# Routing, norm rows and the mixer stage of a two-block transformer kernel: reordered and cut into smaller pieces

## What was changed

In the routing the pair sums are 80 instead of 256 for each head: rows 0 and 1 with 16 columns, 2 and 3 with 8, 4 to 7 with 4, and 8 to 15 with 2. A new function turns the packed position into the two ranks, and the choice of expert numbers is made for each half of the heads as soon as its sums are done. Eight chunks of norm weights are multiplied between the query blocks, and the blocks use three PSUM banks instead of four. ScalarE's copy in `peer_weights` runs over the same elements with the token innermost, and its first cast for the next stage moves up by one group.

The gain rows and the first modulation rows of the tails are loaded within the expert stages before them. The tails use them from there, and the multiplication by the gain is a step of its own (`scaled`) which comes after the next `add`. `l0_moe_out` makes its first `add` ahead of its waits.

In the mixer stage VectorE makes the second half's ReLUs and weights ahead of the sums, TensorE makes `so` in two parts with `ret_scores(1)` between them, ScalarE copies in another order and has a small square root ahead of the squares. GpSimd leaves the barriers after its last stage.

```diff
@@ peer_route
+        NCAND = 5 * TOPK
+        cand = arena(11776, PH, NCAND)
@@ pe_pq
+            for n in range(NPH):
+                ring_wait(e, first_q + n // 4)
+                if n >= 3:
+                    pq_ac.wait(e, ("q", n - 3))
...
+                if after_q(n):
+                    scores(after_q(n))
+                if n >= KC:
+                    vectors(n - KC)
+            scores(ss_names[-NT:])
+            pq_ac.wait(e, ss_names[-1])
+            for m in range(KC, NG0 * KC):
+                vectors(m)
@@ dve_pq
+            def candidates(h0):
+                hs = slice(h0, h0 + HH)
+                for t in range(NT):
+                    for at, i0, i1, w in ((0, 0, 2, 16), (32, 2, 4, 8), (48, 4, 8, 4), (64, 8, 16, 2)):
+                        out = cand[:, HH * t:HH * t + HH, at:at + (i1 - i0) * w].rearrange("p h (i j) -> p h i j", j=w)
+                        ins = V.tensor_tensor(out, bc(V1h[:, t, hs, 0, i0:i1], 3, w), bc(V1h[:, t, hs, 1, 0:w], 2, i1 - i0), ALU.add)
+                c(ins)
+                th = [(t, h) for t in range(NT) for h in range(HH)]
+                top16([cand[:, HH * t + h, :] for t, h in th], ...)
+            def ranks(h0):
...
+                V.tensor_copy(U1f[:, :, 2 * h0:2 * h0 + PH, :], Uu[:, :, 2 * h0:2 * h0 + PH, :])
+                V.tensor_scalar(low, p, TOPK - 1, None, ALU.bitwise_and)
+                c(V.tensor_scalar(sh, p, 4, None, ALU.logical_shift_right))
+                V.tensor_tensor(wide, p, low, ALU.subtract)
+                c(V.tensor_scalar(sh, sh, 1.0, 0.0, ALU.subtract, ALU.max))
+                c(V.scalar_tensor_tensor(wide, wide, float(TOPK), low, ALU.min, ALU.add))
+                c(V.tensor_tensor(wide, wide, sh, ALU.logical_shift_left))
+                V.tensor_scalar(partu[:, 0, :, hs, :], wide, 4, None, ALU.logical_shift_right)
+                c(V.tensor_scalar(rest, wide, TOPK - 1, None, ALU.bitwise_and))
+                c(V.tensor_tensor(partu[:, 1, :, hs, :], rest, sh, ALU.logical_shift_right))
+                for a in range(2):
+                    ins = V.tensor_copy(partf[:, a, :, hs, :], partu[:, a, :, hs, :])
+                c(ins)
+            def pick(h0):     # for 2 t and 2 a: compare, product, reduction over 4 heads x 16 x 16
...
+                candidates((hi - PH) // 2)
+                ranks((hi - PH) // 2)
+                pick((hi - PH) // 2)
@@ act_g
-                nc.scalar.copy(G[:, :, n * GQ:n * GQ + GQ].rearrange("p j q -> p q j"),
-                               PS[:, b, :].rearrange("p (q j) -> p q j", q=GQ)).then_inc(s_gev, 1)
+                nc.scalar.copy(G[:, :, n * GQ:n * GQ + GQ], PS[:, b, :].rearrange("p (q j) -> p j q", q=GQ)).then_inc(s_gev, 1)
-                if n == 2 * NG2 - 2:
+                if n == 2 * NG2 - 3:
@@ load_peer, after the last part
+            sp.wait_ge(s_coef, 112)
+            sp.dma_start(peer_gb, io["final_g"].unsqueeze(0).broadcast_to([P, D])).then_inc(s_fin, 16)
+            sp.dma_start(gain_mix, io["ng_mix0"].unsqueeze(0).broadcast_to([P, D])).then_inc(s_lin[0], 16)
+            load_mod_now(sp, 0, 0)
@@ tail_stage dve, l0_moe_out
+                    add(0, 0)
                     waits()
                     factor()
-                    add(0, 0)
+                    scaled(0, 0)
                     add(0, 1)
+                    scaled(0, 1)
                     add(1, 0)
                     mix_norm(0)
+                    scaled(1, 0)
                     add(1, 1)
+                    scaled(1, 1)
@@ mixers pe
-                    dv_s.wait(e, ("W", 1))
-                    for g in range(2):
-                        pe_s.mark(values(lambda h, s: WS[:, h, s, :], xdt, g, range(4 * g, 4 * g + 4)), ("so", g))
+                    dv_s.wait(e, "mB")
+                    pe_s.mark(values(lambda h, s: WS[:, h, s, :], xdt, 0, range(0, 4)), ("so", 0))
                     ac_s.wait(e, "big")
                     ret_scores(1)
+                    dv_s.wait(e, ("W", 1))
+                    pe_s.mark(values(lambda h, s: WS[:, h, s, :], xdt, 1, range(4, 8)), ("so", 1))
+                    dv_s.wait(e, ("wr", 0))
@@ mixers act
+                    turned(("so", 0), ("oe", 0), 0, 0)
+                    dv_s.wait(e, "cs")
...                                                     # the four copies of "place"
+                    turned(("so", 1), ("oe", 1), 1, 2)
+                    A.activation(sm[:, 181:182], eps_col, ACT.Sqrt)
+                    squares(0)
+                    turned("ho", "he", 6, 4)
+                    squares(1)
                     ac_s.mark(A.activation(ssg, ssg, ACT.Sqrt, bias=eps_col, scale=1.0 / 256), "rt")
+                    turned("ro", "re", 7, 6)
@@ mixers dve
-                    pe_s.wait(e, ("cmp", 5))
-                    dv_s.mark(masked(tmpB, 0, 2, 4), "mB")
-                    ...                                 # the three sums, mark "cs"
                     for i in (2, 3):                    # the ReLUs, marks ("ge", 2), ("ge", 3)
...
                     weights(0)
+                    pe_s.wait(e, ("cmp", 5))
+                    dv_s.mark(masked(tmpB, 0, 2, 4), "mB")
+                    weights(1)
                     ret_weights(0)
-                    weights(1)
+                    dv_s.wait(e, "mB")
+                    ...                                 # the three sums, mark "cs"
                     ret_weights(1)
@@ load_experts
+                    if p == EPG:
+                        row = io[f"ng_mix{layer + 1}"] if layer + 1 < LAYERS else io["final2"]
+                        sp.dma_start(GT, row.unsqueeze(0).broadcast_to([P, D])).then_inc(s_next[layer], 16)
@@ run
+                if kind == "pool" and k == pool_last:
+                    break
+                eng.wait_ge(s_bar, all_at(k))
```

More of the change, by code:

```diff
@@ new lines, in ranks @@
+            def ranks(h0):
+                hs = slice(h0, h0 + HH)
+                p, (low, sh, wide, rest) = posu[:, :, hs, :], [digit[:, j].bitcast(U32) for j in range(4)]
+                V.tensor_copy(U1f[:, :, 2 * h0:2 * h0 + PH, :], Uu[:, :, 2 * h0:2 * h0 + PH, :])
[11 more added lines that the diff above has]
+                c(ins)
@@ L2151, in build, with load_wdt @@
         tails = []
+        s_next = [sem(f"l{layer}_next") for layer in range(LAYERS)]
         s_fin, s_lin = sem("s_fin"), [sem(f"l{layer}_in") for layer in range(LAYERS)]
[L2154 to L2158 removed]
+        def load_wdt(layer):
+            stream.append(lambda sp: sp.dma_start(wdt_raw, io[f"w_dt{layer}"]).then_inc(s_lin[layer], 16))
         NSEG = 3
```

133 lines of the change are left out of this document (54 added, 79 removed).

## What the kernel has to compute

```python
# peer routing, per token and head (8 heads)
s1, i1 = top_k(s[:, :, 0], 16); s2, i2 = top_k(s[:, :, 1], 16)      # of 128 keys each
cand_s = s1[..., :, None] + s2[..., None, :]                        # 256 pair sums
top_s, pos = top_k(cand_s, 16); idx = take(cand_i, pos); gate = softmax(top_s)
# between the blocks
h = rmsnorm(h + gt2 * peer, final_g)
# each of two layers
h = rmsnorm(x, norm_mix_g) * (1 + sc_mix) + sh_mix
mixed = concat([SSD(h), HGRN(h), retention(h)]) @ w_out             # three gated linear recurrences
x = x + g_mix * mixed
x = x + g_ffn * moe(rmsnorm(x, norm_ffn_g) * (1 + sc_ffn) + sh_ffn)
out = rmsnorm(x, final_norm_g)
```

## Where the time went without the edit

| | us |
|---|---|
| median of three runs | 2771.86 |
| lowest and highest | 2768.62, 2773.25 |
| the profiled execution | 2770.81 |
| its span, first to last instruction | 2769.0 |

### One profiled run, no edit

How to read it: one execution, slowest core, us unless ns; L and a number is a source line. 1 busy time by engine, 2 the same in 40 slices (tenths; PEclk the granted TensorE clock), 3 DMA queues, 4 the chain that set the end, 5 groups by cost and what they waited for, 6 DMA issues and landing times. The chain is left out here.

```text
span 2769.0 us, 46927 instructions
## 1 busy us (share of the span) xinstructions
PE 2531.8 (91%) x18674; PEld 2111.9 (76%) x18674; DVE 1905.7 (69%) x2874; ACT 1333.4 (48%) x1758; POOL 35.3 (1%) x67
## 2 busy tenths in 40 slices
PE   5999999798789999999999697899999697899996
PEld 3875999663459999999999695678887584788885
DVE  3775666539996666666666665488887654688886
ACT  3553443210464444444444353377776442577774
POOL 1000000000000000000000100000000100000000
PEclk9999999997899999999999898899999798899998
DMA  7244000246676565666556640399996621599993
GB/s 283 92 141 166 3 3 3 100 167 240 232 244 189 184 188 188 183 189 187 184 189 188 259 155 12 122 358 364 366 363 250 259 92 41 209 369 364 365 363 145
DMA packets 132275, 553.72 MB, mean 200 GB/s; under 512 B 11351, under 2 KB 13575, under 8 KB 106775
## 3 DMA queue, kind: packets, MB, share of 16 engines
q1 hardware_dynamic: 127966, 536.00, 53.7%
q0 software_dynamic: 4160, 15.56, 1.6%
HBM read 549.36 MB, written 2.16 MB: 199 GB/s over the span
## 5 line engine op out<-in xcount | busy, mean ns | idle before, releaser
L254 PE MATMUL PS<-over,over 128*128 128x512 f32 (+1 forms) x3040 | 1063.6, 350 | 30.4 <-DVE over L739 8.4
L255 PE MATMUL PS<-over,over 128*128 128x512 f32 (+1 forms) x3040 | 1054.7, 347 | 0.0
L256 PE MATMUL PS<-over,over 128*128 128x512 f32 (+1 forms) x3040 | 1053.3, 346 | 0.0
L254 PEld LDWEIGHTS PS<-over,over 128*128 128x128 f32 x3040 | 583.8, 192 | 102.3 <-issue 17.1
L256 PEld LDWEIGHTS PS<-over,over 128*128 128x128 f32 x3040 | 582.8, 192 | 69.9
L255 PEld LDWEIGHTS PS<-over,over 128*128 128x128 f32 x3040 | 583.9, 192 | 66.5 <-issue 0.5
L2990 DVE TENSOR_TENSOR over<-ring,over 128x2048 fp32r<-128x2048 f32 x240 | 548.8, 2291 | 77.5 <-ACT over L2931 76.5
L2931 ACT CAST over<-ring 128x2048 fp32r<-128x2048 f32 x240 | 457.8, 1914 | 37.2 <-PE PS L256 37.2
L1905 DVE TENSOR_TENSOR over<-ring,over 128x1024 fp32r<-128x1024 f32 x256 | 312.8, 1223 | 107.3 <-ACT over L1901 107.3
L1901 ACT CAST over<-ring 128x1024 fp32r<-128x1024 f32 x256 | 267.7, 1047 | 178.6 <-PE PS L256 174.1
L1914 ACT ACTIVATE ring<-PS 128x256 f32<-128x256 f32 x128 | 49.2, 384 | 232.7 <-PE PS L256 232.7
(11 more groups left out here) (458 smaller groups left out, 2479.8 us busy)
## 6 DMA issues: line engine op xcount, KB each, us to landing
ring<-in_w_gate SPq DMA_DIRECT2D x80, 1024.0 KB, 5.1
ring<-in_w_up SPq DMA_DIRECT2D x80, 1024.0 KB, 7.5
ring<-in_w_down SPq DMA_DIRECT2D x80, 1024.0 KB, 7.9
ring<-in_mod_w SPq DMA_DIRECT2D x64, 1024.0 KB, 7.2
ring<-in_peer_u SPq DMA_DIRECT2D x128, 512.0 KB, 3.5
ring<-in_peer_v SPq DMA_DIRECT2D x128, 512.0 KB, 4.1
ring<-in_w_in SPq DMA_DIRECT2D x12, 2048.0 KB, 10.3
ring<-in_dn_w SPq DMA_DIRECT2D x8, 2048.0 KB, 8.3
```

Of the source, the lines that this page charges most:

```text
L254: nc.tensor.matmul(out, lhs[0], rhs[0], start=start, stop=False)
L255: nc.tensor.matmul(out, lhs[0], rhs[1], start=False, stop=False)
L256: return nc.tensor.matmul(out, lhs[1], rhs[0], start=False, stop=stop)
```

## Forecast, written ahead of the run

Stages have different limits: TensorE in the experts, VectorE in routing and peer_weights, a chain across engines in the mixers. Terms 9.8 + 0.5 + 3.2 + 2.2 + 4.0 + 15.0 = 34.7 us gave 2737 us, range 2727 to 2750.

## On the chip

The kernel now needs 1.5% less time.

| | before | changed |
|---|---|---|
| median, us | 2772.56 (2768.62 to 2775.55, 4 runs) | 2728.86 (2727.92 to 2731.46, 4 runs) |
| profiled execution, its span | 2770.81, 2769.0 | 2727.92, 2726.1 |

The ratio is 0.9845, with a 95% interval of 0.9828 to 0.9862. The change takes 43.7 us away; the sum of the prediction was 34.7 (2737, range 2727 to 2750). Direction and range hold, and 9 us of the gain are not in the sum.

A forecast was written before the change was run, and what follows sets the result against it.

The forecast's parts named there:

- Routing, 9.8 us: Routing stage: VectorE sets the end and gets 10.4 us less work, the exp is exposed; 9.8 us saved, bounds 6 to 12.
- The straight line below 128 values: Routing: top-16 time extrapolated linearly from 256 and 128 values, giving 8.03 us for 80 values, 14.7 us less in two.
- peer_weights, 0.5 us: peer_weights stage: VectorE is the pace, so a faster ScalarE copy gives little; 0.5 us gained, at most 2.
- rival D: peer_weights: ScalarE's copy, with hopping PSUM reads, becomes the bound; 51 us longer at 2.5 us a copy, 2788; chance 0.06.
- Peer_out, 3.2: Peer_out: with rows already loaded, VectorE's first norm waits for the root instead of a DMA; 3.2 us saved.
- Layer-0 tail, 2.2: Layer-0 tail: one 512 KB load ahead of the modulation load goes, one add moves under the wait; 2.2 us, 1.4 to 3.2.
- Last tail, 4.0: Last tail: the load VectorE waited for goes, 3.5 us, and ScalarE's last squares begin 0.4 earlier; 4.0 us saved.
- rival E: Expert stages: the early loads cost there, at 89% of DMA, what the tails gain; 2742; chance 0.06.
- Mixers, 7.5 each: Both mixer stages: earlier value products and a shorter ScalarE end; 7.5 us each, 15.0 for two, bounds 4 to 10 each.
- A: Mixer stages: late handovers and TensorE's low clock leave only half the gain, 4 us each; 2744; chance 0.14.
- B: Routing: VectorE's 40 small operations cost 0.1 us more each and nothing is gained below 128 values; 2745; chance 0.12.
- C: Mixers stay at 2.4 GHz, modulation load lands 2 us earlier: 2732.6, or 2731 if the copy frees TensorE; chance 0.14.

The follow-up runs named there:

- u_vec: The changed kernel with the 24 norm-weight chunks again behind all query blocks and four PSUM banks for these; median 2735.24 us, 0.9874 of before.
- u_copy: The changed kernel with ScalarE's copy in peer_weights again writing at a hop of 1 KB per element; median 2732.66 us, 0.9869 of before.
- u_tails: The changed kernel with the norm rows loaded behind the barriers again and the tails' orders of before; median 2742.41 us, 0.9893 of before.
- u_act: The changed kernel with ScalarE's order of before in the mixers, VectorE's and TensorE's orders as changed; median 2737.34 us, 0.9883 of before.

## Review

### Why the prediction was right, and where its sizes were off

- **Routing, 9.8 us: right.** Measured 10.0 in the first pair of traces. The straight line below 128 values held (8.03 worked out, 8.02 measured), so did the pair sums (1.4, 1.34), the ranks (2.9, 2.83), the choice (24 x 1.25, steps of 1.26), the exp's exposed part (0.55, a wait of 0.48), and the end of the weight chain (697; its last copy ends at 696.70, in a trace that is 1.6 us ahead when the routing begins, so 1.3 late). That the chain "would set the end now, had it stayed" is shown by u_vec, and more strongly than I put it: all 10 us hang on it. What I read as its end, the copy at 709.44, had the table load and the exp behind it, to 711.76.
- **peer_weights, 0.5 us: nothing that stands out** (0.2 in the first pair of traces). The copy fell to 585 ns, far below the 1.7 us bound, which ends rival D; the stage didn't notice, as u_copy shows. The table of hopping operands in the Trainium skill (Vector Engine (DVE) Microarchitecture Reference, "Measured stream behaviour on trn2"), by which I let the copy "stay near its time", is for VectorE and does not carry over: a PSUM read by ScalarE that hops, with runs of four written, costs what the plain 128x512 copy costs (L1608, 0.58 us).
- **Peer_out, 3.2: right** (3.2; 2.9 by u_tails), with the 1 us wait for the root that I named.
- **Layer-0 tail, 2.2: measured 3.4** (3.4 to 3.9 in the three traces, 3.8 by u_tails). The term that was too small is the modulation load: I took 1.2 us for the missing 512 KB load ahead of it, and from its issue to its user it fell from 6.79 to 4.99 us, with 0.45 of issue on top, 2.2. (512 KB at 346 GB/s are 1.5 us, not the 1.4 that I wrote; nothing hangs on it.)
- **Last tail, 4.0: right** (4.1; 4.3 by u_tails). The price in the expert stages, taken as nothing, is not to be seen, so rival E is out.
- **Mixers, 7.5 each: right** (7.4 and 8.3). I had worked out 6.3 at the low clock and 9.2 at full clock and chose between them. With a short low stretch, as the changed kernel has it in all its traces, the gain is 7.3 to 8.8, and with none 10.1 to 10.3, just above my bound of 10; a low clock all through came in no trace of the new order. Of the two terms, ScalarE's end of the chain was right (3.1 forecast, 3.1 against before, 3.4 by u_act), and the earlier value products gave more (3.2 forecast at the low clock, 4.3 measured in layer 0 with the clock up again after 3.4 us).
- **The step that I left out: GpSimd's exit.** The diff takes it out of the last barriers, and I priced it nowhere, because no wait in the profile named it there. It is worth 2.6 us: the end waited for the 5.21 us DRAIN of GpSimd's program, and now waits for the store of the result, which is there 2.6 us sooner.
- **Not foreseen, and not explained: 3.7 us in layer 1's projections,** a stretch of low clock that this kernel does not have. The stretches before the routing add 1.6 that other traces of the same code do not show. Nothing in the forecast stands for these 5.3 us, and without them the difference of the spans would be 37.6, 2.9 above the sum.

For what the change touches the sum was 4.5 us short (39.2 against 34.7): 2.6 at the end, 1.2 in the layer-0 tail, 0.8 in the layer-1 mixers, the others about even. The rest of the 8 us between the spans' difference and the sum is the clock's, 5.3, less the 1.6 given back. Of the rivals, A and B did not come; C did in part, the modulation load 1.8 us faster, the clock at 2.4 GHz for all but 3.4 us of the mixers up to the reciprocal, and the time came out below C's 2731 to 2732.6.

### What to carry to other kernels

Where two chains end a stage within a few us of each other, shorten both or neither: each half of the routing's change measured as nothing and both as 10 us. In a stage of small matmuls a better order can pay twice: here it also cut the time at 1.2 GHz from 10.2 us to 3.4 or none. And an engine that has no more work should leave the barriers, so that what closes its program runs under the others' work; no view of waits points to it, only the gap between the last operation and the end of the span, and the engine's own last instructions.

### What was not expected of the hardware

- The same program differs from itself in stretches of 3.4 to 13.7 us at 1.2 GHz at fixed places, with TensorE busy throughout. One of 3.4 or 6.8 us is worth 1.5 to 3.7 us, and a kernel's stages that were never touched moved by up to 4.7 us between traces (the delta rule's stretch). A part of this change that is worth 2 us can only be read in its own stage.
- Three executions of one program agreed on having none of these at one place, where eleven other programs, with the same instructions there, all had it.
- GpSimd, idle since before the last experts, closes its program with a DRAIN of 5.21 us, and costs 2.6 us at the end if it must pass the last barriers first (5.7 against 3.1 us behind VectorE's last operation).
- MAX8, FIND_INDEX8 and MATCH_REPLACE8 follow the row's length down to 80 values: a whole top 16 of eight rows takes 15.36 us for 256, 10.03 for 128 and 8.02 for 80.
